# Normalising and transposing the mixed rows in two pairs of token tiles, in a one-layer encoder trunk with a mixture of experts

### Which function is being tuned?

```python
gm_out  = gmlp_mixer(proj[..., :o1], ...)            # (512, 512), gated spatial mixing
mla_out = mla_mixer(proj[..., o1:], ...)             # (512, 512), 8 heads, block-causal attention
mixed = concatenate([rms_norm(gm_out,  out_norm_g[:512]),
                     rms_norm(mla_out, out_norm_g[512:])], axis=-1)
x = x + g1 * (mixed @ w_out)
h = rms_norm(x, norm_ffn_g) * (1.0 + sc2) + sh2
x = x + g2 * moe_ffn(h, ...)                         # 64 experts, top 8, and a shared one
```

### What does the change do?

Tiles 0 and 1 are normalised during the heads of tile 3: the square root for them is taken on ACT at step 22, DVE normalises tile 0 at step 24 and tile 1 at step 25, and TensorE transposes half a tile (four 128x128 blocks, into bank 7) at each of steps 25, 27, 29 and 31. After the heads the output projection starts with tile 0; tiles 2 and 3 are normalised during it, and TensorE transposes them (16 blocks, banks 4 to 7) between the projections of tiles 0 and 1. The norm's gain is multiplied in as a row on DVE, in the same instruction as the reciprocal deviation, where before it was a column applied when the transposed chunks were read; its row is loaded after the gFFN row has been used. The ACT pass that scaled the attention half is gone, and DVE normalises both halves. `mixT_high` and `mixT_low` become two buffers each, of two tiles.

```diff
+        MIX_AT = 25
+        def mixed_group(i):
+            n, r = divmod(i - MIX_AT, 2)
+            return n if r == 0 and 0 <= n < T else None
+        def mixT_bank(n):
+            return bank[SIDE if n < T else n][:]
...
# TensorE
+            def mixed_transposes(n):
+                t, half = divmod(n, 2)
+                if n % 2 == 0:
+                    pe.wait_ge(mix_v, 2 * t + 2)
+                if n == 0:
+                    pe.wait_ge(gate_ok, GG)
+                elif n <= T:
+                    pe.wait_ge(mixT_low_ok, n)
+                for c in range(4):
+                    last = pe.transpose(mixT_bank(n)[:, c * P:(c + 1) * P], mixed[:, t, half * 4 + c::C], ident[:])
+                last.then_inc(mixT_tr, 1)
             def beside_head(i):
+                if mixed_group(i) is not None:
+                    mixed_transposes(mixed_group(i))
...
-            pe.wait_ge(mix_ok, 1)
-            pe.wait_ge(mix_v, 1)
-            for c in range(C):
-                if c >= 6:
-                    pe.wait_ge(mixT_low_ok, c - 5)
-                for t in range(T):
-                    last = pe.transpose(bank[c % 6][:, t * P:(t + 1) * P], mixed[:, t, c::C], ident[:])
-                last.then_inc(mixT_tr, 1)
+            pe.wait_ge(wout_ok, 4)
+            pe.wait_ge(mixT_low_ok, T)
+            out_projection(0)
+            for n in range(T, 2 * T):
+                mixed_transposes(n)
+            out_projection(1)
+            pe.wait_ge(mixT_low_ok, 2 * T)
+            out_projection(2)
+            out_projection(3)
...
# ACT
+            def mixed_std(pair):
+                act.wait_ge(oss_ok, (T + 2, 2 * T)[pair])
+                act.activation(oss[:, 2 * pair:2 * pair + 2], ..., ACT.Sqrt, ...).then_inc(std_ok, 1)
+            def mixed_high(n):
+                act.wait_ge(mixT_tr, n + 1)
+                act.copy(mixT_part(mixT_high, n), mixT_bank(n)...).then_inc(mixT_high_ok, 1)
             for i in range(NI):
...
                 beside_head(i)
+                if i == 13:
+                    squares_of(0, 1, 0)
                 if 16 <= i < 16 + T:
                     squares_of(i - 16, 0, i - 15)
+                if i == 21:
+                    squares_of(1, 1, T + 1)
+                if i == 22:
+                    mixed_std(0)
+                if i == 29:
+                    squares_of(2, 1, T + 2)
-            act.wait_ge(rstd_ok, RSTD_OUT)
-            for t in range(T):
-                last = act.activation(mixed[:, t, GW:D], mixed[:, t, GW:D], ACT.Copy, scale=oss[:, t, 1:2])
-            last.then_inc(mix_ok, 1)
-            for c in range(C):
-                act.wait_ge(mixT_tr, c + 1)
-                act.activation(mixT_high[:, c, :], bank[c % 6][:], ACT.Copy, scale=on_g[:, c:c + 1]).then_inc(mixT_high_ok, 1)
+            squares_of(T - 1, 1, T + 3)
+            mixed_std(1)
+            for n in range(T, 2 * T):
+                mixed_high(n)
...
# DVE
+            def mixed_norm(t):
+                dve.wait_ge(ld["gffn"], 32)
+                dve.wait_ge(o_ok, t + 1)
+                for s in range(2):
+                    part_of = slice(s * GW, (s + 1) * GW)
+                    dve.scalar_tensor_tensor(mixed[:, t, part_of], mixed[:, t, part_of], oss[:, t, s:s + 1], on_gb[:, part_of], ALU.mult, ALU.mult).then_inc(mix_v, 1)
+            def mixed_low(n):
+                dve.wait_ge(mixT_high_ok, n + 1)
+                dve.tensor_tensor(mixT_part(mixT_low, n), mixT_bank(n)..., mixT_part(mixT_high, n).bitcast(F32), ALU.subtract).then_inc(mixT_low_ok, 1)
             for i in range(NI):
                 row_max(i)
...
+                if i == MIX_AT - 1:
+                    mixed_rstd(0)
+                    mixed_norm(0)
+                if i == MIX_AT:
+                    mixed_norm(1)
+                if mixed_group(i - 2) is not None:
+                    mixed_low(mixed_group(i - 2))
+            mixed_low(T - 1)
             outputs(T - 1)
+            dve.wait_ge(o_ok, T)
+            mixed_rstd(1)
+            mixed_norm(2)
+            mixed_norm(3)
...
             for t in range(T):
                 residual(t)
+                if t == 0:
+                    for n in range(T, 2 * T):
+                        mixed_low(n)
                 norm2(t)
```

More of the change, by code:

```diff
@@ L71, in trunk_kernel @@
     MAXX = 32
-    NSMALL = 9
+    NSMALL = 8
     scale = float(QD) ** -0.5
@@ L142, in trunk_kernel @@
         w_out_low = [at(f"w_out_low{i}", kb, [P, C // 2, D], F32R) for i, kb in enumerate((40, 143))]
-        mixT_high = at("mixT_high", 80, [P, C, S], F32R)
-        mixT_low = at("mixT_low", 159, [P, C, S], F32R)
+        mixT_high = [at(f"mixT_high{i}", kb, [P, C, 2 * P], F32R) for i, kb in enumerate((159, 80))]
+        mixT_low = [at(f"mixT_low{i}", kb, [P, C, 2 * P], F32R) for i, kb in enumerate((167, 88))]
+        junk = at("junk", 124, [P, GW])
         h2 = at("h2_sb", 126, [P, T, D])
@@ L238, in trunk_kernel @@
         xeT_low.append(at("xeT_low1", place[0] + 4, [P, C, P], F32R))
+        on_gb = at("out_norm_rows", place[0], [P, D])
         ln_g = small("ln_g", [P, GW])
@@ L248, in trunk_kernel @@
         kn_g = small("kn_g", [P, QD])
-        on_g = small("on_g", [P, C])
         rbias = small("rbias", [P, NE])
@@ L284, in trunk_kernel @@
             "up_mm", "up_ok", "sq_ok", "ssq_ok", "qkstd_ok", "ang_ok", "trig_ok", "qk_ok", "qkT_tr", "qkT_ok"))
-        (s_mm, nmax_ok, exp_ok, pT_tr, pT_ok, av_mm, o_ok, mix_v, oss_ok, mix_ok, mixT_tr, out_mm,
+        (s_mm, nmax_ok, exp_ok, pT_tr, pT_ok, av_mm, o_ok, mix_v, oss_ok, mixT_tr, out_mm,
          x1_ok, ss2_ok, h2_ok, st_h2, h2T_tr, h2T_ok, rt_mm, sco_ok, selm_ok, pos_mm, lmat_ok, list_mm,
          list_ok) = (sem(n) for n in (
-            "s_mm", "nmax_ok", "exp_ok", "pT_tr", "pT_ok", "av_mm", "o_ok", "mix_v", "oss_ok", "mix_ok",
+            "s_mm", "nmax_ok", "exp_ok", "pT_tr", "pT_ok", "av_mm", "o_ok", "mix_v", "oss_ok",
             "mixT_tr", "out_mm", "x1_ok", "ss2_ok", "h2_ok", "st_h2", "h2T_tr", "h2T_ok", "rt_mm",
@@ L307, in trunk_kernel @@
             "oute_ok", "st_x", "posx_ok"))
-        STD_X, STD_LAT, STD_V, STD_OUT, STD_X2 = 1, 3, 4, 5, 6
+        STD_X, STD_LAT, STD_V, STD_OUT, STD_X2 = 1, 3, 4, 5, 7
         RSTD_X, RSTD_LAT, RSTD_OUT = 1, 2, 3
@@ L387, in trunk_kernel, with mixT_part @@
         GATE_AT = 10
+        MIX_AT = 25
+        def mixed_group(i):
+            n, r = divmod(i - MIX_AT, 2)
+            return n if r == 0 and 0 <= n < T else None
+        def mixT_part(m, n):
+            t, half = divmod(n, 2)
+            return m[t // 2][:, half * 4:half * 4 + 4, t % 2 * P:(t % 2 + 1) * P]
+        def mixT_bank(n):
+            return bank[SIDE if n < T else n][:]
         UP_BANKS = 7
@@ L451, in _ @@
                 sp.dma_start(w_out[half][:], w_out_v[:, half * (C // 2):(half + 1) * (C // 2)]).then_inc(ld_wout[half], 16)
+            sp.wait_ge(g2_ok, 1)
+            sp.dma_start(on_gb[:], bcast(a["out_norm_g"], D)).then_inc(ld["gffn"], 16)
             sp.wait_ge(av_mm, NI)
@@ L808, in _, with out_projection @@
                 weighted_values(i)
-            pe.wait_ge(mix_ok, 1)
-            pe.wait_ge(mix_v, 1)
-            for c in range(C):
-                if c >= 6:
-                    pe.wait_ge(mixT_low_ok, c - 5)
-                for t in range(T):
-                    last = pe.transpose(bank[c % 6][:, t * P:(t + 1) * P], mixed[:, t, c::C], ident[:])
-                last.then_inc(mixT_tr, 1)
-            pe.wait_ge(wout_ok, 4)
-            pe.wait_ge(mixT_low_ok, C)
-            for t in range(T):
-                tokens = slice(t * P, (t + 1) * P)
+            def out_projection(t):
+                tokens = slice(t % 2 * P, (t % 2 + 1) * P)
                 for m in range(2):
@@ L828, in _ @@
                     for c in range(C):
-                        last = three_passes(bank[i % 4][:], mixT_high[:, c, tokens], mixT_low[:, c, tokens],
+                        last = three_passes(bank[i % 4][:], mixT_high[t // 2][:, c, tokens], mixT_low[t // 2][:, c, tokens],
                                             w_out_high[c // 2][:, c % 2, cols], w_out_low[c // 4][:, c % 4, cols], c == 0, c == C - 1)
                     last.then_inc(out_mm, 1)
+            pe.wait_ge(wout_ok, 4)
[7 more added lines that the diff above has]
+            out_projection(3)
             def h2_transposes(t):
@@ L1057, in load_smalls @@
                     (kn_g[:], bcast(a["k_norm_g"], QD)),
-                    (on_g[:], a["out_norm_g"].rearrange("l (p c) -> p (l c)", c=C)),
                     (rbias[:], bcast(a["router_bias"], NE)),
@@ L1177, in beside_head @@
                 t, f = values_of(i), heads_of(i)
+                if mixed_group(i) is not None:
+                    mixed_high(mixed_group(i))
                 if t is not None and t < T - 1:
@@ L1194, in squares_of @@
                     act.wait_ge(o_ok, t + 1)
```

(24 more changed lines are left out.)

### What did one profiled run look like?

How to read it: one execution, slowest core, us unless ns; L and a number is a source line. 1 busy time by engine, 2 the same in 40 slices (tenths; PEclk the granted TensorE clock), 3 DMA queues, 4 the chain that set the end, 5 groups by cost and what they waited for, 6 DMA issues and landing times.

```text
span 1024.0 us, 14092 instructions
## 1 busy us (share of the span) xinstructions
PE 942.3 (92%) x4259; PEld 718.0 (70%) x4260; DVE 826.0 (81%) x1281; ACT 603.2 (59%) x1058; POOL 265.5 (26%) x179
## 2 busy tenths in 40 slices
PE   1899999996999989999999999999999998999985
PEld 1654575675887757777878877777777776777763
DVE  4888758443548659989999999999998998999884
ACT  4215354675022257767777777776776776777661
POOL 1000000540002313333443342423232333242312
PEclk9999999998999989999999999999999999999998
DMA  9996200400159679999999999999999999999982
GB/s 349 397 381 254 83 0 21 165 1 11 68 201 400 193 231 353 374 379 349 363 372 367 377 352 337 359 355 369 348 366 370 327 357 352 348 364 346 331 260 34
DMA packets 94256, 288.36 MB, mean 282 GB/s; under 512 B 19560, under 2 KB 20072, under 8 KB 93328
## 3 DMA queue, kind: packets, MB, share of 16 engines
q1 hardware_dynamic: 72000, 250.13, 64.6%
q0 software_dynamic: 19056, 36.89, 14.9%
q10 hardware_dynamic: 3168, 0.94, 0.4%
HBM read 282.50 MB, written 39.98 MB: 315 GB/s over the span
## 4 chain that ended last, share of the span: by engine, by line
PE 43%; DMA 27%; SPq 17%; issue 5%; DVE 4%; ACT 3%; POOL 1%; POOLq 0%; DVEq 0%; ACTq 0%
DMA out<-oute,src_tab 20%; SPq L469 11%; PE bank L663 6%; PE bank L624 6%; PE bank L626 6%; PE bank L625 6%; SPq L474 5%; PE bank L719 3%; DMA xe<-h_rows,src_tab 3%; PE bank L856 3%; DMA w_d<-in_w_exp_down 2%; PE bank L757 2%; PE bank L895 2%; PE bank L776 2%; DMA x_sb<-in_x 1%
## 5 line engine op out<-in xcount | busy, mean ns | idle before, releaser
L1667 DVE TENSOR_TENSOR gu_low<-w_gu,gu_high 128x1024 fp32r<-128x1024 f32 (+1 forms) x256 | 267.3, 1085 | 12.1 <-ACT gu_high L1253 9.0
L1253 ACT CAST gu_high<-w_gu 128x1024 fp32r<-128x1024 f32 (+1 forms) x256 | 230.0, 953 | 53.6 <-PE bank L626 43.4
L570 POOL DMA_INDIRECT out<-oute,src_tab x64 | 127.2, 1987 | 407.3 <-DMA out<-oute,src_tab 313.7
L624 PE MATMUL bank<-gu_high,xeT_high 128*128 128x512 f32 x448 | 182.2, 407 | 2.1 <-DVE xeT_low L1667 2.1
L626 PE MATMUL bank<-gu_high,xeT_low 128*128 128x512 f32 x448 | 176.5, 394 | 0.0
L625 PE MATMUL bank<-gu_low,xeT_high 128*128 128x512 f32 x448 | 175.9, 393 | 0.0
L1667 DVE TENSOR_TENSOR d_low<-w_d,d_high 128x1024 fp32r<-128x1024 f32 x128 | 150.5, 1217 | 7.3 <-ACT d_high L1259 7.3
L1259 ACT CAST d_high<-w_d 128x1024 fp32r<-128x1024 f32 x128 | 128.1, 1049 | 34.7 <-PE bank L626 20.7
L624 PE MATMUL bank<-d_high,hwT_high 128*128 128x512 f32 x256 | 107.6, 420 | 6.2 <-DVE hwT_low L1667 4.7
L895 PEld LDWEIGHTS bank<-ident,xe 128*128 128x128 f32 x512 | 65.5, 192 | 55.5 <-issue 54.5
L626 PE MATMUL bank<-d_high,hwT_low 128*128 128x512 f32 x256 | 102.6, 401 | 0.0
(11 more groups left out here) (298 smaller groups left out, 1344.3 us busy)
## 6 DMA issues: line engine op xcount, KB each, us to landing
w_gu<-in_w_exp_gate SPq DMA_DIRECT2D x128, 512.0 KB
w_gu<-in_w_exp_up SPq DMA_DIRECT2D x128, 512.0 KB
w_d<-in_w_exp_down SPq DMA_DIRECT2D x128, 512.0 KB
ada_w<-in_w_ada SPq DMA_DIRECT2D x8, 2048.0 KB
first_w<-in_w_ada SPq DMA_DIRECT2D x3, 2048.0 KB, 23.0
w_out<-in_w_out SPq DMA_DIRECT2D x2, 2048.0 KB, 9.7
w_lat_sb<-in_w_in SPq DMA_DIRECT2D x1, 2688.0 KB, 23.2
x_sb<-in_x SPq DMA_DIRECT2D x1, 2048.0 KB, 13.9
```

Of the source, the lines that this page charges most:

```text
L570: pool.indirect_dma_start(out_rows, bass.IndirectOffsetOnAxis(ap=rows, axis=0), oute[i][:], None, bounds_check=last_row, oob_is_err=False, ...
L624: pe.matmul(dst, xh, wh, start=start, stop=False)
L1253: act.copy(gu_high[half][:, m, 0:SPLIT[half]], w_gu[half][i][:, m, 0:SPLIT[half]]).then_inc(gu_high_ok[half], 1)
L1667: return dve.tensor_tensor(low, whole, high.bitcast(F32), ALU.subtract)
```

### What were the times without the change?

| what | us |
|---|---|
| median of 3 runs (lowest to highest) | 1026.44 (1023.9 to 1030.13) |
| the profiled execution, its time and its span | 1025.75, 1024.0 |
| attention heads end on TensorE | about 236.8 |
| first matmul of the output projection | 251.19 |
| last matmul of the output projection | about 295 |
| first load of expert weights issued | 301.84 |
| a DVE scalar_tensor_tensor over 128x512 float32 (L1540, x4) | 0.75 each |
| a DVE tensor_tensor over 128x512 float32 (L1553, x4) | 0.69 each |
| an ACT copy of a bank of 512 columns (L1173) | 0.58 |
| an ACT Square over 128x512 (L1195) | 0.64 |

### Faster or slower?

Change in run time: -1.1%.

The changed kernel took 1016.72 us (median of 4 runs, 1013.73 to 1020.0) against 1027.62 us for the kernel before (4 runs): a ratio of 0.9888, 95% interval 0.9852 to 0.9923, so 11.5 us less, give or take 3.6 (the two medians differ by 10.9 us). Its profiled execution took 1018.98 us, with a span of 1017.2 us.

What follows compares the result with a forecast made beforehand. TensorE was taken to limit tile 3's heads, and a 14.40 us serial chain the stretch before the projection. 14.4 - 3.5 - 2 - 0.5 - 1 gave 7.4 us of gain, so 1019 us, range 1014.5 to 1023.5.

Steps and rivals of the forecast that it cites:

- the serial chain between the last attention head and the output projection: Between heads and projection: 14.40 us with TensorE working only 5.88; the change takes the whole 14.4 us off the path.
- The transposes: On TensorE, half in the heads and half between the tiles: eight groups of four at 0.44 us, 3.5 us.
- The stall in the heads: Square root at step 22: two table loads of 1.28 us and 0.3 us of work; stall put at 2 us.
- the norms on DVE: Normalisations at steps 24 and 25, 1.5 us each against 1.36 us of slack; may cost 0.5 us.
- The 0.94 us: In tile 3's heads: ACT's wait for TensorE in every 2.2 us step, taken as slack for the square root.
- its way to a loss: In the heads, waits over 7 us lower the clock, expert stage order worsens: about 1030 us; chance of slower 0.05.
- Handoffs between engines: A cost the change may add, put at another 1 us.
- The sum: Gain of the whole change: 14.4 - 3.5 - 2 - 0.5 - 1, or 7.4 us.
- the expert stage moves as a block: After the last output tile: DMA engines and TensorE are full from 400 to 1000 us, so the gain lasts.

### Why was the prediction right, and where its terms were off?

It forecast 1019 us (1014.5 to 1023.5); 1016.72 us was measured, and 1019.13 us when the changed kernel was run again. The times lie closer than the gains: 7.4 us was forecast, and the medians differ by 10.9 and 10.3 us, since the kernel before ran at 1027.62 and 1029.45 us here and not at the 1026.44 us that the forecast started from. The main cause is the one it named: the serial chain between the last attention head and the output projection, 14.4 us, in which TensorE mostly waited, is off the path. Outputs, squares, table load, root, norm, transposes and split now run beside matmuls. The first projection matmul comes 0.66 us after the last head's product instead of 14.44 us. When all four tiles were put back behind the heads, with the new arithmetic kept, the kernel took 0.9988 of the time before (0.9955 to 1.0021), with 14.25 us between that product and the projection: the overlap is the gain, not the cheaper arithmetic.

- **Which half of the change carries it.** The prediction didn't split it. With the second pair of tiles transposed before the first projection, the kernel was at 0.9962 of before, about 7 us slower than the changed one, give or take about 5; in its trace the projection came 8.4 us later behind the last product, and 1.3 us were won back behind it. With the first pair put after the heads instead, the trace from tile 3's first score matmul to the last projection matmul was only 1.9 us longer: 5.6 us more stood open before the projection, and the heads were 3.69 us shorter. So the projection of tiles 0 and 1 covering the preparation of tiles 2 and 3 is worth about 7 us, and work beside the last heads about 2.
- **The transposes.** Forecast: 3.5 us at full clock. Measured: four cost 0.44 us beside a head, sixteen 1.78 us between the projections, 3.54 us in all. In the gap before, where TensorE had been idle for 6.28 us, the first twenty took 4.54 us, 0.23 us each at a granted clock of 0.52, near the level of 1.2 GHz; between the projections it is 0.11 us each at 1.00, the level of 2.4 GHz. The Trainium skill, page "TensorE: Matmul & The Clock Gate", section "Part 1: The HAM clock gate (the "warmup" mystery)", states that the array runs at 1.2 GHz after idling. The trace agrees. In a second trace of the kernel before a low clock (0.58 over the first 3.8 us of the projection) also slowed the first projection matmuls, at a cost of 1.5 us; this part of the gain was missing from the sum.
- **The stall in the heads.** Forecast: 2 us for the table loads, and 0.5 us for the norms on DVE. Measured: from tile 3's first score matmul to the last product the heads take 23.96 us against 20.27, so 3.69 us more, of which the transposes are 1.76 and the stalls 1.93. TensorE waited 1.69 us behind the two table loads. The norms on DVE cost nothing that shows: the first tile's began while ACT was still loading, and after the second tile's DVE waited 0.59 us for TensorE again. The 0.5 us was a mis-sized term. (The 0.94 us that were read as ACT's wait for TensorE end with DVE's row maximum, which had itself waited 1.36 us for TensorE's scores.)
- **The clock in the heads.** The prediction named longer waits in the heads that lower the clock as its way to a loss. In both traces of the changed kernel the clock stayed at 1.00. But in the trace with the second pair transposed before the projection, where the heads' code is the same, the 1.69 us wait was followed by 10.43 us at a clock of 0.51, and the heads took 5.0 us longer. Whether the wait caused it stays open, and so does how often it happens.
- **Handoffs between engines.** Forecast: 1 us. Measured: 0.66 us, from the last head's product to the projection.
- **The sum, from tile 3's first score matmul to the last projection matmul.** 14.44 - 0.66 - 3.69 - 1.78 = 8.3 us, against 7.4 us forecast; 9.8 us against the second trace of before (79.59 against 69.82 us).
- **The rest.** The shift reaches the expert stage whole: the first load of expert weights comes at 290.80 us instead of 301.84. Of these 11.0 us, 2.8 us are not the change's: they stood already at tile 3's first score matmul, and were gone when the same kernel ran again (216.78 us instead of 213.73). That the expert stage moves as a block was only argued: in seven traces it took 722 to 730 us. The two shortest are both of the kernel before and the five of the new code are longer, but a stage made longer would narrow the gain, and both ratios, 0.989, say more than the 8.3 us do. What lies between 8.3 to 9.8 us in the traces and about 11 us by the ratios is inside the intervals, and no run explains it.

### What carries over to other kernels?

When a phase change leaves the busiest engine waiting for a chain of norm, transpose and split over all tiles, split it by tiles and let the first tiles' matmuls cover the chain of the others. Most of the gain lay there (about 7 us), and the harder fitting of work between the heads added 2 us, at the price of a stall that in one trace of three was followed by half clock. Price such a chain by what remains exposed behind the last input, and count the slower clock that the wait leaves behind.

### What did the runs show of the hardware that was not expected?

Two switches of the activation table in a row, to the root and back to the exponential, cost little more than their own rows, as the prediction had assumed: the first load starts at 214.62 us, and the exponential behind the second starts at 217.53 us, so 2.91 us with the root's 0.30 us. The Trainium skill, page "ScalarE: Activation LUTs", section "What ACT_TABLE_LOAD costs", states about 1283 ns for the load and about 1380 ns of drain with it, 2.66 us for each switch. The load agrees (1.28 us), the drain does not show here, and the measurement decides.

A short wait was once followed by a long low clock. With the second pair transposed before the projection, TensorE worked at a clock of 1.00 up to the table loads, was idle behind them for 1.69 us, and then ran for 10.43 us at 0.51 without being idle. In the two traces of the changed kernel the same wait in the same place was followed by a clock of 1.00. No run says what makes the difference.

The same program meets low clock at different places. In one execution of the changed kernel it was granted 0.83 from 20 to 60 us and 1.00 from 120 to 180; in others 0.91 at 120 to 140 and at 160 to 180. In the variant just told it was 0.75 on average over the first 20.66 us of tile 3's heads, where other traces of the same code show 1.00. Comparing two single traces from one fixed point of the program to another, as close around the change as it goes, kept most of that out (not the low clock in the heads, which lay between the two points): the stretch around the change took 69.82 and 69.84 us in two executions whose starts lay 3 us apart.
